# One semaphore step per four transposed-copy instructions, the first square between the token tiles, and the norm-factor matmuls inside the first products

**Profile.** The page is one execution under the profiler, slowest core; times in us unless marked ns, Lnnn a source line. Parts: engine busy times, 40 slices in busy tenths (PEclk is TensorE's granted clock), DMA queues, the critical chain, the costliest instruction groups (busy, mean ns, idle before and its releaser), DMA issues.

```text
span 2867.3 us, 49595 instructions
## 1 busy us (share of the span) xinstructions
PE 2716.7 (95%) x18914; PEld 2483.2 (87%) x18914; DVE 1681.4 (59%) x2177; ACT 1329.5 (46%) x2075; POOL 145.1 (5%) x231
## 2 busy tenths in 40 slices
PE   6899998999899989999998899999999999998998
PEld 6789987899799869989997589999887998987898
DVE  4765557655555575565564555565555556556655
ACT  3544435444444464444443544454455445445543
POOL 0000000000000020000000300000011000001000
PEclk9999999999999999999997999999999999999999
DMA  4346642466566436657654056666545665653664
GB/s 130 105 149 191 191 126 88 161 177 178 168 193 180 135 124 185 189 162 197 181 169 141 1 169 189 192 171 181 154 133 179 181 196 163 190 154 112 177 185 130
DMA packets 575825, 457.10 MB, mean 159 GB/s; under 512 B 19276, under 2 KB 537956, under 8 KB 575716
## 3 DMA queue, kind: packets, MB, share of 16 engines
q1 hardware_dynamic: 573124, 453.47, 54.5%
q10 hardware_dynamic: 2560, 2.10, 0.3%
q0 software_dynamic: 32, 0.02, 0.0%
HBM read 452.37 MB, written 1.07 MB: 158 GB/s over the span
## 4 chain that ended last, share of the span: by engine, by line
issue 79%; PE 8%; DVE 5%; ACT 2%; POOL 2%; DVEq 1%; POOLq 1%; DMA 1%; SPq 0%; ACTq 0%
DVE lo_a L430 2%; POOL small L2080 1%; POOLq L2079 1%; ACT hi_a L418 1%; POOL arena L1127 1%; PE gu L861 1%; PE gu L862 1%; PE gu L863 1%; DVE small L1094 1%; PE gu L1319 0%; PE gu L869 0%; PE gu L868 0%; ACT arena L1409 0%; PE gu L867 0%; DVEq L1456 0%
## 5 line engine op out<-in xcount | busy, mean ns | idle before, releaser
L430 DVE TENSOR_TENSOR lo_a<-raw_a,hi_a 128x2048 fp32r<-128x2048 f32 (+1 forms) x313 | 711.5, 2273 | 390.4 <-ACT hi_a L418 389.1
L668 PE MATMUL gu<-xT_lo,hi_a 128*128 128x256 f32 x3360 | 825.7, 283 | 0.0
L667 PE MATMUL gu<-xT_hi,hi_a 128*128 128x256 f32 x3360 | 825.5, 283 | 0.0
L418 ACT ACTIVATE hi_a<-raw_a 128x2048 fp32r<-128x2048 f32 (+1 forms) x313 | 590.5, 1887 | 140.7 <-PE acc L1349 28.2
L668 PEld LDWEIGHTS gu<-xT_lo,hi_a 128*128 128x128 f32 x3360 | 645.5, 192 | 7.8
L667 PEld LDWEIGHTS gu<-xT_hi,hi_a 128*128 128x128 f32 x3360 | 644.8, 192 | 7.8
L732 ACT ACTIVATE arena<-arena 128x256 f32<-128x256 f32 x220 | 92.0, 418 | 885.1 <-DVE arena L744 885.1
L672 PE MATMUL gu<-xT_hi,lo_a 128*128 128x256 f32 x3360 | 473.7, 284 | 11.2 <-DVE lo_a L430 11.2
L672 PEld LDWEIGHTS gu<-xT_hi,lo_a 128*128 128x128 f32 x3360 | 434.2, 192 | 13.0 <-DVE lo_a L430 13.0
L680 PE MATMUL acc<-hi_b,h_hi 128*128 128x512 f32 x800 | 313.8, 392 | 0.0
L680 PE MATMUL acc<-lo_b,h_hi 128*128 128x512 f32 x800 | 313.7, 392 | 0.0
(11 more groups left out here) (310 smaller groups left out, 3566.7 us busy)
## 6 DMA issues: line engine op xcount, KB each, us to landing
raw_a<-in_ffn_w_in SPq DMA_DIRECT2D x352, 512.0 KB, 5.6
raw_b<-in_ffn_w_out SPq DMA_DIRECT2D x176, 512.0 KB, 3.7
raw_a<-in_w_in SPq DMA_DIRECT2D x52, 512.0 KB, 4.7
raw_a<-in_w_gate SPq DMA_DIRECT2D x44, 512.0 KB, 4.8
raw_a<-in_w_up SPq DMA_DIRECT2D x44, 512.0 KB, 6.0
raw_b<-in_w_down SPq DMA_DIRECT2D x44, 512.0 KB, 3.7
raw_a<-in_w_out SPq DMA_DIRECT2D x24, 512.0 KB, 4.4
raw_a<-in_c_w_in SPq DMA_DIRECT2D x24, 512.0 KB, 4.6
```

The costliest lines, as they stand in the source:

```text
L418: nc.scalar.activation(a_view(hi_a, par)[:, :, 0:width], a_view(raw_a, par)[:, :, 0:width], ACT.Copy).then_inc(a_hi, 1)
L430: nc.vector.tensor_tensor(a_view(lo_a, par)[:, :, 0:width], a_view(raw_a, par)[:, :, 0:width], a_view(hi_a, par)[:, :, 0:width].bitcast(F3 ...
L667: nc.tensor.matmul(o, w, xT_hi[:, kt, :], start=(kt == 0), stop=False)
L668: nc.tensor.matmul(o, w, xT_lo[:, kt, :], start=False, stop=False)
```

**Starting point.**

| | before |
|---|---|
| median of 3 runs, us | 2867.45 (2866.75 to 2869.25) |
| the profiled execution's own time, us | 2869.25 |
| its span, us | 2867.3 |
| mean granted TensorE clock | 0.98 |
| PE busy | 2716.7 us (95%) |
| PE weight load busy | 2483.2 us (87%) |
| VectorE busy | 1681.4 us (59%) |
| ScalarE busy | 1329.5 us (46%) |
| GpSimd busy | 145.1 us (5%) |
| HBM read | 452.37 MB, 158 GB/s |

**Reference program.**

```python
def rms_norm(x, g):
    xf = x.astype(jnp.float32)
    y = xf * lax.rsqrt(jnp.mean(xf * xf, axis=-1, keepdims=True) + NORM_EPS)
    return (y * g.astype(jnp.float32)).astype(x.dtype)

def swiglu_2(h, w_in, w_out):
    gate, up = jnp.split(h @ w_in, 2, axis=-1)
    return (jax.nn.silu(gate) * up) @ w_out

# first block, each of 2 layers
h = h + hybrid_mixer(rmsnorm(h, norm_mix[layer]), ...)
h = h + swiglu(rmsnorm(h, norm_ffn[layer]), w_gate[layer], w_up[layer], w_down[layer])
# second block, each of 4 layers
x = x + 0.5 * rms_norm(swiglu_2(rms_norm(x, g[0]), ffn_w_in[i, 0], ffn_w_out[i, 0]), g[1])
hm = rms_norm(x, g[2])
...
x = x + rms_norm(m, g[3])
x = x + 0.5 * rms_norm(swiglu_2(rms_norm(x, g[4]), ffn_w_in[i, 1], ffn_w_out[i, 1]), g[5])
```

**Modification.** Three edits. ScalarE's copies to `xT_hi` step the semaphore `turn_hi` once per group of four instead of at each copy, and TensorE and VectorE wait for groups (TensorE waited for each copy of the second token tile). The loop that squared both token tiles behind all copies is gone, so `square_x` of the first tile, with the drain ahead of it, now stands between the first tile's eight copies and the second's. And `rows_pe`, which stood behind the 48 matmuls of the first products, now stands before the last eight of them.

```diff
@@ pre_act
                     for kt in range(4 * h, 4 * h + 4):
-                        nc.scalar.activation(xT_hi[:, kt, t * P:(t + 1) * P], turn_bank[:, t, h, kt % 4, :],
-                                             ACT.Copy, scale=col(kt)).then_inc(turn_hi, 1)
-            for t in range(NT):
+                        ins = nc.scalar.activation(xT_hi[:, kt, t * P:(t + 1) * P], turn_bank[:, t, h, kt % 4, :],
+                                                   ACT.Copy, scale=col(kt))
+                    ins.then_inc(turn_hi, 1)
                 square_x(act, s, t)
@@ pre_dve
             for h in range(2):
-                dve.wait_ge(turn_hi, 16 * s.pre + 8 + 4 * h + 4)
+                dve.wait_ge(turn_hi, 4 * s.pre + 2 + h + 1)
@@ first_products
             for part in range(3):
                 for q in range(2):
-                    if part == 2:
-                        pe.wait_ge(turn_lo, 2 * s.pre + q + 1)
+                    if part == 2 and q == 1:
+                        rows_pe(pe, s)
+                    if part != 1:
+
+                        pe.wait_ge((turn_hi, None, turn_lo)[part], (4 * s.pre + 2 + q + 1, None, 2 * s.pre + q + 1)[part])
                     for kt in range(4 * q, 4 * q + 4):
-                        if part == 0:
-                            pe.wait_ge(turn_hi, 16 * s.pre + 8 + kt + 1)
@@ ffn_in_pe
                 first_products(pe, s, gu[:, pm, :], w_hi, w_lo).then_inc(a_used, 1)
-                rows_pe(pe, s)
                 return
```

**Outcome.** The edit cost 0.58% of the run time.

The changed kernel takes 2883.53 us (median, 2882.91 to 2888.08), beside 2867.65 us for the kernel before on the same chip: 1.0058 times as long, 95% interval 1.0041 to 1.0076, or about 16 us more. The profiled execution took 2882.36 us itself. A ratio is not taken from the medians, so it can differ a little from their quotient.

What follows compares the result with a forecast made beforehand. The prediction took the chain to the second slot's remainder, ending in VectorE's split, to bound most of the sixteen stage starts. Terms -3.2, -2, +1.6 and +0.8 us summed to about -3 us: 2864.5 us, range 2857 to 2873.

Steps and rivals of the forecast that it cites:

- TensorE's later start: At the last attention-to-ffn start: first products wait for four copies and come 0.35 us later; 0.4 us left after part one.
- the idle time ahead of the second slot: At the attention-to-ffn start TensorE stood 1.34 us idle for the second slot's remainder; this was to hide the 0.4 us.
- the split of the second slot: VectorE's last link of the chain to the remainder; at the attention-to-ffn start the chain was to end about 0.9 us earlier.
- the forecast loss of 0.4 us: At each ffn-to-ffn start and the one after the final norm: TensorE is the limit, about +0.4 us each.
- The four mixer-to-ffn starts: Four second-block starts like the attention-to-ffn one: each gains some 0.8 us, -3.2 us together.
- the four ffn-to-mixer starts: Starts where the split is next after diag: -0.5 us each, -2 us together.
- the four starts of ffn behind ffn or the final norm: Starts where TensorE is the limit: about +0.4 us each, +1.6 us together.
- the first block's four: Starts whose sixteen copies run without a gap: copies 1.3 us later, nearly hidden by waits, +0.2 us each, +0.8 us together.
- The delay of the second tile's copies: At the last attention-to-ffn start: the square moved into ScalarE's 0.98 us gap makes these copies start about 0.35 us later.
- The row matmuls inside the first products: The moved row matmuls at stage starts: off the path, since rb is used behind the split; no time given.
- The prediction's rival: TensorE limits most starts; later copies paid in full, 0.4 to 1.3 us at all sixteen: about +12 us, 2879 us; chance 0.17.

**Why the prediction was wrong.**

The change made the kernel 16 us slower (2867.65 to 2883.53 us, ratio 1.0058, interval 1.0041 to 1.0076); forecast were 3 us less and a range up to 2873 us.

**The main cause.** TensorE's clock. With the square between the two token tiles and semaphore steps by groups of four, TensorE begins its first products (the 48 matmuls of a stage's first weight slot) only 4.6 us after ScalarE's first copy, where it had begun them at 2.55 to 3.67 us. Meanwhile it has only the transposes of `x` to do, the granted clock falls from 1.00 to 0.50 (2.4 to 1.2 GHz), and the 48 dense matmuls that follow run into that stretch: at one ffn-to-ffn start the first sixteen took 3.43 us instead of 2.21. Three findings show it. The starts with half clock went from 6 to 13 of 16, and the full-rate time lost in them from 13.7 to 32.4 us, while in the rest of the program it was 42.4 and 39.1 us. With order and waits of the changed kernel, but dummy matmuls in the time that TensorE only waited, the kernel took 2867.34 us: 16 us less, the whole loss. And the old order with dummy matmuls took 2869.33 us, so that the two orders differ by nothing of that size once the clock holds. The Trainium skill has this in "TensorE: Matmul & The Clock Gate", section "What's actually happening": the array's clock is gated by how busy TensorE has been of late. The trace agrees: at that ffn-to-ffn start TensorE was busy 1.31 us of the 3 us in which the clock began to fall.

**The step that failed.** The prediction said that of TensorE's later start 0.4 us would be left and that the idle time ahead of the second slot would hide it. It reckoned every start at one fixed clock, put the cost of a changed clock at nothing without a reason, and asked only which wait ends last. Reckoned so, it was nearly right: at the last attention-to-ffn start the split of the second slot ended 13.99 us after the first copy and ends at 12.90 us now, 1.09 us earlier (forecast 0.9), and the matmul that needs it came at 12.96 us in the changed kernel with dummy matmuls, beside 14.05 before. (Part of this gain is the old order's own slow clock at that start: in the kernel before with dummy matmuls the split ended at 13.53 us.) But in the changed kernel it comes at 14.81 us, long after its remainder is there. The lower clock turned a gain of 1.1 us into a loss of 0.8 us. In one ffn-to-ffn start the forecast loss of 0.4 us is 0.5 us with the clock held (12.77 beside 12.25 us) and 1.8 us without (14.04).

**The sum without the clock.** The forecast was -3 us over sixteen starts; the changed kernel with dummy matmuls gave -1.3 us against before in the time from the first copy to the second slot. The four mixer-to-ffn starts gave -2.4 us (forecast -3.2), the four ffn-to-mixer starts -2.3 (forecast -2), the four starts of ffn behind ffn or the final norm +2.7 (forecast +1.6), the first block's four +0.7 (forecast +0.8). None is off by much, and the two that are off by about 1 us were too hopeful. Against the kernel before with dummy matmuls the same sum is +0.9 us (2.2 - 1.3), too little to show in the times: with the clock held, the new order gains nothing. (The delay of the second tile's copies, forecast at the last attention-to-ffn start as 0.35 us, is 0.34 by its own terms and measured 0.16.)

**The row matmuls inside the first products.** They were said to be off the path, and they are: with them put back behind the products the changed kernel took 2884.16 us beside 2883.53.

**The other side.** The prediction's rival was a loss of about 12 us, from first products that start later at all sixteen starts. It had the right place and nearly the right size, but slower was given only 0.17, and its mechanism was that the delay is paid directly. That is not what happened: the delay itself is hidden or made up by the earlier split (2867.34 us with it and the clock held); what is paid is the clock. That the size nearly fits is luck.

**Why no single edit shows it.** The moved square alone delays the first products to 3.8 us, brings half clock to 13 starts and took 2864.89 us, no loss: its products end 9.9 to 11.3 us after the first copy, so that the second slot's remainder, there at 10.4 to 12.9 us, is still nearly the last to come. The groups alone took 2874.32 us, 6 us more. Both took 2884.16 us, 16 us more. Delay and slow stretch first use up slack, and are paid only beyond it; in the starts with half clock the changed kernel ends its first products 12.2 to 13.6 us after the first copy, when the second slot's remainder has been there since 10.4 to 12.9 us. Why the groups alone cost more than the square alone, with much the same sums for the delay (61.5 and 60.8 us), was not isolated: the square also makes the chain behind it earlier, which the groups do not.

**What could have been seen ahead.** The profile before had six starts at half clock, in a page row whose tenths hardly show it; a stretch-by-stretch look at the granted clock would have shown that the starts stood at the edge. At the last attention-to-ffn start part of the second tile's transposes and of the first products ran at 0.50 already.

**What to carry to other kernels.**

At a stage boundary where TensorE has little to do, a microsecond more of waiting is not free even if it is hidden behind another wait: read the granted clock of the stretch, and price the dense work behind it at half rate. Coarser semaphore steps on the copies that feed the first matmuls and work placed between those copies add up, and the sum shows only when both pass the slack. Whether the clock or the order is at fault is told by one run, with dummy matmuls in the waiting time; where nothing had been lost they gave nothing (2869.33 beside 2868.45 us).

**What was not expected of the hardware.**

- The clock fell without one long stand. At the ffn-to-ffn start looked at, the waits were 0.85 to 1.37 us each, with eight transposed blocks between them, and TensorE still showed busy time of 1.41 and 1.31 us in two stretches of 3 us; the clock was at 0.50 in the third. Ten dummy matmuls (8 and 12 records, busy 1.06 and 1.50 us) at the same place held it at 1.00.
- A square of 128x1024 with its accumulator read took 1.24 us from its start to the next square's (2669.97 to 2671.21), but the copies behind it started 1.05 us after it (2679.27 to 2680.32), so the second tile's copies came only 0.16 us later in that start (3.31 us after the first copy, beside 3.15), not the 0.35 us of the forecast.
- The copies are no faster without their semaphore steps: eight took 2.17 us before and 2.16 to 2.18 us after.
